# Output and down projections with the tokens stationary, and a residual kept as tokens by channels

### What does this kernel compute?

```python
x = x + merged @ w_out[i]                          # (256,2048) @ (2048,2048)
h = rms_norm(x, norm_ffn_g[i])
u = causal_dwconv(h @ w_up[i], ffn_conv_w[i])
u_g, u_v = jnp.split(u, 2, axis=-1)
x = x + (jax.nn.silu(u_g) * u_v) @ w_down[i]       # (256,5632) @ (5632,2048)
g = jax.nn.sigmoid(rms_norm(x, norm_ple_g[i]) @ w_ple_gate[i])
x = x + g * (p[i] @ w_ple[i])
```

### Which lines change?

The `w_out` and `w_down` chunks use `token_chunk`. The residual lives in `xtok` (tokens by channels); `xT` is only used at the start. Each group of 512 new channels is added into `xtok` (`x_add`), squared on ScalarE with a sum per token (`x_squares`), transposed by TensorE in 8 blocks of 128x128 (`turn_x`), and scaled and split into `h_hi` and `h_lo` (`x_high`, `x_low`). The token sums by folds on VectorE and a matmul with ones are gone, and so are the 32 transposes in the last product.

```diff
+        def turn_x(g, number, busy):
+            wait_taken(pe, number)
+            if busy is not None:
+                pe.wait_ge(unit_split, busy)
+            for j in range(QD):
+                for t in range(TT):
+                    k = QD * g + j
+                    mm = nc.tensor.transpose(turned(g)[:, j, t * P:(t + 1) * P], xtok[:, t, k * P:(k + 1) * P], ident[:])
+            mm.then_inc(x_turned, 1)
...
             elif name == "wout":
                 pe.wait_ge(unit_split, U_M + j // 2 + 1)
-                feature_chunk(c, s, m_hi, m_lo, 2 * j, first, last)
+                token_chunk(c, s, m_hi, m_lo, 2 * j, first, last)
...
-            if c == LAST["ple", 2]:
-                pe.wait_ge(xsum_ready, 4)
-                pe.wait_ge(unit_full, U_P + 1)
-                token_total(fa_flat, sqsum).then_inc(xss, 1)
-        pe.wait_ge(ms_ready, 8)
+            for q in range(4):
+                if c == LAST["wout", q] + 1:
+                    turn_x(q, NUMBER["wout", q], U_X1 + q - 1 if q >= 2 else None)
+        pe.wait_ge(unit_split, U_X1 + 3)
         spread(8, fa_flat, 1)
...
+                    token_chunk(DOWN1 + half * n + j, half, f_hi, f_lo, 2 * j, j == 0, j == n - 1, i, 2 * n)
         up(UP2, PAIRS2, NG_UP2, False)
-        down(DOWN2, K2, NG_DOWN2, U_F + PAIRS1)
+        n = K2 // 2
+        for g in range(4):
+            number = NG_DOWN2 + g
+            wait_taken(pe, number - 2)
+            for j in range(n):
+                if g == 0 and j % 2 == 0:
+                    pe.wait_ge(unit_split, U_F + PAIRS1 + j // 2 + 1)
+                token_chunk(DOWN2 + g * n + j, number % 2, f_hi, f_lo, 2 * j, j == 0, j == n - 1)
+                if g and j == 1:
+                    turn_x(g - 1, number - 1, U_X2 + g - 2 if g >= 3 else None)
...
-                if g == 1 and j < 4:
...
-                    for t in range(TT):
-                        for k in range(QD):
-                            mm = nc.tensor.transpose(dst[:, t, k * P:(k + 1) * P], xT[:, 4 * j + k, t * P:(t + 1) * P], ident[:])
-                    mm.then_inc(x2_turned, 1)
-            if g == 0:
-                pe.wait_ge(xsum_ready, 8)
-                token_total(fa_flat, sqsum).then_inc(xss, 1)
+                if g == 0 and j == 1:
+                    turn_x(3, number - 1, U_X2 + 2)
...
+        def x_squares(g, number):
+            wait_taken(act, number)
+            for t in range(TT):
+                last = A.activation(sqx[:, t, :], xtok[:, t, g * W:(g + 1) * W], ACT.Square, accum_out=small[:, 4 * t + g:4 * t + g + 1])
+            last.then_inc(ssq_ready, 1)
+        def x_high(g, n, gain):
+            act.wait_ge(x_turned, n + 1)
+            for j in range(QD):
+                k = QD * g + j
+                last = A.mul(h_hi[:, k, :], turned(g)[:, j, :], par[:, gain + k:gain + k + 1])
+            last.then_inc(unit_high, 1)
...
+        def x_add(g, last_chunk, number):
+            dve.wait_ge(chunk_used, last_chunk + 1)
+            v = xtok[:, :, g * W:(g + 1) * W]
+            V.tensor_tensor(v, v, tokens(acc[number % 2]), ALU.add).then_inc(taken[number % 2], 1)
+        def x_low(g, u, gain):
+            dve.wait_ge(unit_high, u + 1)
+            for j in range(QD):
+                k = QD * g + j
+                last = V.scalar_tensor_tensor(h_lo[:, k, :], turned(g)[:, j, :], par[:, gain + k:gain + k + 1],
+                                              h_hi[:, k, :].bitcast(F32), ALU.mult, ALU.subtract)
+            last.then_inc(unit_split, 1)
```

More of the change, by code:

```diff
@@ L149, in trunk @@
     h_lo = new("h_lo", [P, KD, S], F32R)
-    xT = new("xT", [P, KD, S])
+    xtok = new("xtok", [P, TT, D])
     full = new("full", [P, 2, QD, S])
@@ L168, in ar @@
         return at(name, shape, dtype, arena + int(kb * KB))
-    xtok = ar("xtok", [P, TT, D], 0)
+    xT = ar("xT", [P, KD, S], 0)
     junk = ar("junk", [P, 4 * TT, W], 48)
@@ L210, in trunk @@
     ptok = ar("ptok", [P, TT, PLE], 76)
-    sqx = ar("sqx", [P, QD, S], 0)
-    sqfold = ar("sqfold", [P, S], 4)
-    sqsum = ar("sqsum", [P, S], 5)
+    sqx = ar("sqx", [P, TT, W], 0)
     upg = ar("upg", [P, QD, 2 + S], 0)
@@ L221, in trunk @@
     ple = ar("ple", [P, TT, D], 68.5)
-    x2tok = ar("x2tok", [P, TT, D], 20.5)
     gt2 = ar("gt2", [P, TT, W], 8.5)
@@ L264, in trunk @@
     p_turned = sem("p_turned")
-    x_new, xsq_ready, xsum_ready, xss = sem("x_new"), sem("xsq_ready"), sem("xsum_ready"), sem("xss")
+    x_turned = sem("x_turned")
     tap_ready, cg_ready, tg_ready = sem("tap_ready"), sem("cg_ready"), sem("tg_ready")
-    x2_turned, x2_taken = sem("x2_turned"), sem("x2_taken")
     r2_ready, pg_ready, out_ready = sem("r2_ready"), sem("pg_ready"), sem("out_ready")
     tile0_sums, tile_gate = sem("tile0_sums"), sem("tile_gate")
-    cv_ready, folded = sem("cv_ready"), sem("folded")
+    cv_ready = sem("cv_ready")
     def unit_dst(u):
@@ L286, in unit_dst, with tokens, turned @@
             return m_hi[:, k:k + 4, :], m_lo[:, k:k + 4, :], 4
-        k = 4 * (u - U_X1)
-        return h_hi[:, k:k + 4, :], h_lo[:, k:k + 4, :], 4
+        raise AssertionError(u)
+    def tokens(a):
+        return a[:].rearrange("p (t j) s -> p t (j s)", t=TT)
+    def turned(g):
+        return (fa if g % 2 == 0 else fb)[:].rearrange("p b (j s) -> p (b j) s", j=2)
     def wait_taken(eng, n):
@@ L717, in up @@
                         feature_chunk(c0 + 8 * part + j, part, h_hi, h_lo, 2 * j, j == 0, j == 7, i, 16)
[L719 to L727, removed]
-        up(UP1, PAIRS1, NG_UP1, True)
-        down(DOWN1, K1, NG_DOWN1, U_F)
-        up(UP2, PAIRS2, NG_UP2, False)
-        down(DOWN2, K2, NG_DOWN2, U_F + PAIRS1)
+        n = K1 // 2
+        up(UP1, PAIRS1, NG_UP1, True)
+        with pe.Fori(0, 2) as i:
+            for half in range(2):
+                pe.wait_ge(taken[half], i + NG_DOWN1 // 2)
+                for j in range(n):
+                    if half == 0 and j % 2 == 0:
+                        pe.wait_ge(unit_split, U_F + j // 2 + 1)
+                    token_chunk(DOWN1 + half * n + j, half, f_hi, f_lo, 2 * j, j == 0, j == n - 1, i, 2 * n)
+        up(UP2, PAIRS2, NG_UP2, False)
+        n = K2 // 2
+        for g in range(4):
+            number = NG_DOWN2 + g
+            wait_taken(pe, number - 2)
+            for j in range(n):
+                if g == 0 and j % 2 == 0:
[3 more added lines that the diff above has]
+                    turn_x(g - 1, number - 1, U_X2 + g - 2 if g >= 3 else None)
         for g in range(4):
@@ L936, in _ @@
                     earlier()
-                    unit(U_X1 + g)
-                if c == LAST["wout", g] + 3:
+                    x_squares(g, NUMBER["wout", g])
+                if c == LAST["wout", g] + 5:
                     earlier()
[L940 to L943, removed]
+                    x_high(g, g, R_FFN)
         def taps0(k, src, dst, col, i, need):
@@ L967, in up @@
                 earlier()
-                unit_to_high(0, full[:, 0, :, :], f_hi[:, bass.ds(i * QD, QD), :], need=i + (u0 + 1))
+                unit_to_high(0, full[:, 0, :, :], f_hi[:, bass.ds(i * QD, QD), :], need=i + (u0 + 1 - 4))
                 for k in range(23, 28):
@@ L981, in _ @@
         n = K2 // 2
[L982 to L992, removed]
+        for c in range(DOWN2 + 12, END + 4):
             if c < END:
                 high(c)
[L995 to L999, removed]
+            if c >= PLEG + 12:
+                earlier()
+            for g in range(4):
+                if c == DOWN2 + n * g + n + 3:
+                    earlier()
+                    x_squares(g, NG_DOWN2 + g)
+                if c == DOWN2 + n * g + n + 4:
+                    earlier()
+                    x_high(g, 4 + g, R_PLE)
             for g in range(3):
@@ L1091, in _, with x_mean @@
             unit(U_H + c)
+        def x_add(g, last_chunk, number):
[9 more added lines that the diff above has]
+            last.then_inc(unit_split, 1)
+        def x_mean(n):
+            dve.wait_ge(ssq_ready, n)
+            step(V.tensor_reduce(ms[:, 0:TT], small[:, 0:4 * TT].rearrange("p (t q) -> p t q", t=TT), AX_X, ALU.add))
+            sync()
+            V.tensor_scalar(ms[:, 0:TT], ms[:, 0:TT], 1.0 / D, EPS, ALU.mult, ALU.add).then_inc(ms_ready, 1)
         def glu():
@@ L1347, in _ @@
                     earlier()
[L1348 to L1367, removed]
+                    x_add(g, LAST["wout", g], NUMBER["wout", g])
+                if c == LAST["wout", g] + 5:
                     earlier()
-                    unit(U_X1 + g)
+                    x_low(g, U_X1 + g, R_FFN)
             if c == UP1 + 1:
                 earlier()
-                dve.wait_ge(xss, 1)
-                V.tensor_scalar(ms[:, 0:TT], fa[:, 0, 0:TT], 1.0 / D, EPS, ALU.mult, ALU.add).then_inc(ms_ready, 1)
+                x_mean(5)
             if c == UP1 + 3:
@@ L1448, in _ @@
                         dve.wait_ge(chunk_used, i * (2 * n) + (DOWN1 + half * n + n))
```

(37 more changed lines are left out.)

### Where does the old version spend its time?

The page is one execution under the profiler, slowest core; times in us unless marked ns, Lnnn a source line. Parts: engine busy times, 40 slices in busy tenths (PEclk is TensorE's granted clock), DMA queues, the critical chain, the costliest instruction groups (busy, mean ns, idle before and its releaser), DMA issues.

```text
span 1654.6 us, 31828 instructions
## 1 busy us (share of the span) xinstructions
PE 1639.9 (99%) x12970; PEld 1605.2 (97%) x12970; DVE 1028.1 (62%) x1203; ACT 750.2 (45%) x869; POOL 31.4 (2%) x53
## 2 busy tenths in 40 slices
PE   7999999999999999999999999999999999999998
PEld 7989998999999999999999999999999999999987
DVE  6599655655566546566576666664446666675754
ACT  5444444434555444444544454443334445444453
POOL 5000000000000000000000000000000000000000
PEclk9999999999999999999999999999999999999999
DMA  7555544555555565555555556555555555555554
GB/s 234 180 178 179 167 152 153 166 166 155 178 163 163 179 185 170 192 179 191 179 173 174 190 184 192 179 185 184 180 188 168 178 190 179 194 177 188 177 182 149
DMA packets 154282, 294.42 MB, mean 178 GB/s; under 512 B 9383, under 2 KB 11795, under 8 KB 154192
## 3 DMA queue, kind: packets, MB, share of 16 engines
q1 hardware_dynamic: 153648, 292.85, 55.1%
q0 software_dynamic: 512, 0.27, 0.1%
q10 hardware_dynamic: 32, 0.01, 0.0%
HBM read 291.00 MB, written 2.10 MB: 177 GB/s over the span
## 4 chain that ended last, share of the span: by engine, by line
PE 99%; DMA 0%; DVE 0%; ACT 0%; SPq 0%; issue 0%; DVEq 0%; ACTq 0%
PE acc L449 29%; PE acc L450 29%; PE acc L451 28%; PE acc L474 3%; PE acc L476 3%; PE acc L475 3%; PE fb L554 1%; DMA xtok<-in_x 0%; PE fa L491 0%; PE fa L508 0%; PE fa L568 0%; PE fb L587 0%; ACT junk L795 0%; PE fb L577 0%; PE fb L508 0%; PE fb L588 0%
## 5 line engine op out<-in xcount | busy, mean ns | idle before, releaser
L1045 DVE TENSOR_TENSOR w_lo<-raw,w_hi 128x1024 fp32r<-128x1024 f32 x550 | 669.6, 1223 | 583.0 <-ACT w_hi L778 582.9
L778 ACT CAST w_hi<-raw 128x1024 fp32r<-128x1024 f32 x550 | 571.0, 1047 | 679.4 <-PE acc L451 604.0
L449 PE MATMUL acc<-h_hi,w_hi 128*128 128x256 f32 x2704 | 769.2, 284 | 3.1 <-DVE h_lo L1051 3.1
L451 PE MATMUL acc<-h_hi,w_lo 128*128 128x256 f32 x2704 | 765.8, 283 | 0.0
L450 PE MATMUL acc<-h_lo,w_hi 128*128 128x256 f32 x2704 | 765.8, 283 | 0.0
L449 PEld LDWEIGHTS acc<-h_hi,w_hi 128*128 128x128 f32 x2704 | 519.7, 192 | 3.7 <-issue 3.3
L450 PEld LDWEIGHTS acc<-h_lo,w_hi 128*128 128x128 f32 x2704 | 519.6, 192 | 0.1
L451 PEld LDWEIGHTS acc<-h_hi,w_lo 128*128 128x128 f32 x2704 | 519.6, 192 | 0.0
L450 PE MATMUL acc<-f_lo,w_hi 128*128 128x256 f32 x704 | 199.2, 283 | 0.0
L451 PE MATMUL acc<-f_hi,w_lo 128*128 128x256 f32 x704 | 198.9, 282 | 0.0
L449 PE MATMUL acc<-f_hi,w_hi 128*128 128x256 f32 x704 | 197.3, 280 | 0.0
(11 more groups left out here) (261 smaller groups left out, 1307.8 us busy)
## 6 DMA issues: line engine op xcount, KB each, us to landing
raw<-in_w_up SPq DMA_DIRECT2D x176, 512.0 KB, 3.5
raw<-in_w_gate SPq DMA_DIRECT2D x96, 512.0 KB, 3.8
raw<-in_w_in SPq DMA_DIRECT2D x90, 512.0 KB, 3.5
raw<-in_w_down SPq DMA_DIRECT2D x88, 512.0 KB, 4.3
raw<-in_w_out SPq DMA_DIRECT2D x32, 512.0 KB, 4.3
raw<-in_w_ple_gate SPq DMA_DIRECT2D x32, 512.0 KB, 4.3
raw<-in_w_moba_out SPq DMA_DIRECT2D x16, 512.0 KB, 3.5
raw<-in_w_conv_out SPq DMA_DIRECT2D x8, 512.0 KB, 3.5
```

Source lines behind the costliest of these rows:

```text
L449: nc.tensor.matmul(dst, stat_hi, mov_hi, start=first, stop=False, skip_group_check=True)
L451: return nc.tensor.matmul(dst, stat_lo, mov_hi, start=False, stop=last, skip_group_check=True)
L778: A.copy(w_hi[:, c % RING, :], raw[:, c % RING, :]).then_inc(chunk_high, 1)
L1045: V.tensor_tensor(w_lo[:, c % RING, :], raw[:, c % RING, :], w_hi[:, c % RING, :].bitcast(F32), ALU.subtract).then_inc(chunk_split, 1)
```

### How fast was the old version?

| what | before |
|---|---|
| time, median of 3 runs | 1655.7 us |
| span of the profiled execution | 1654.6 us |
| TensorE matmuls, busy | 1639.9 us (99%), 12970 instructions |
| VectorE, busy | 1028.1 us (62%) |
| ScalarE, busy | 750.2 us (45%) |
| granted TensorE clock | full in all 40 slices |
| mean DMA rate | 178 GB/s |
| `w_lo` subtraction, 128x1024, VectorE | 1223 ns each, 550 of them |
| `w_hi` copy, 128x1024, ScalarE | 1047 ns each, 550 of them |

### Faster or slower?

Change in run time: -0.19%.

The changed kernel took 1653.3 us (median of 10 runs, 1652.85 to 1655.95), the kernel before 1656.3 us (10 runs, 1655.46 to 1660.16): a ratio of 0.9981, with a 95% interval from 0.9972 to 0.999. It is faster by 3 us, where 14 were forecast, and it lies above the forecast range of 1638 to 1648 us.

The account below looks back on a forecast made before the run. TensorE was taken to bound the kernel where the change acts. From 1655.7 us, less 18.6 (chunks) and 1.0 (token sums), plus 3.6 (transposes) and 1.8 (wait), it predicted 1641.5 us, range 1638 to 1648 us.

Parts of the forecast that it names:

- TensorE bounds the kernel there and stays the bound: In the w_out stretch TensorE was taken as busy all 92 us at the full clock, with the vector engines waiting for it.
- A chunk falls from 2.875 to 2.72 us, 18.6 us over 120 chunks: In 32 + 88 chunks, 512-column matmuls at the last product's pace replace 256-column ones: 0.155 us less each, 18.6 us.
- Four more groups of transposes at 0.90 us, 3.6 us: Eight groups of eight transposes on TensorE where four were, each costing 0.90 us: 3.6 us added.
- The token sums gone, 1 us: Two sums by a matmul with ones go from TensorE, at most 0.5 us each: 1 us less together.
- A new wait of some 2 us at the norm behind `w_out`: Behind w_out the norm's spread waits for the mean, queued on VectorE behind the last quarter's low part: some 2 us late.
- the 1.8 us of the sum: The last term added in the forecast's sum, 1.8 us, beside the likely new wait at the norm behind w_out.
- The transposes stall at each boundary, the strongest way to lose: At eight boundaries transposes wait for the addition and two PSUM tiles, 2 us or more each: about 1658 us; slower given 0.02.

### Why was the prediction wrong?

**TensorE bounds the kernel there and stays the bound: right.** It is busy 99% of the span before and after, and in the two projections it runs at the full clock and waits for no other engine and no DMA.

**A chunk falls from 2.875 to 2.72 us, 18.6 us over 120 chunks: wrong, and this is the step that failed.** The pace of the token form (128 tokens stationary, 512 weight columns moving) was read where it ran, in the last product, and carried to `w_out` and `w_down`. There a chunk took 2.811 us after, against 2.880 before: 120 x 0.069, or 8.3 us, 10.3 us less than the forecast had. The 512-column matmuls start 226.6 ns apart with `h` stationary but 234.3 ns with `m` and `f`. The main cause is where these tiles lie: the pace of a matmul depends on the distance in bytes, modulo 256, between the activation tile and the weight ring, the buffers through which the weight chunks stream. The ring and `h` are 0 apart; the arena, the block of memory in which `m`, `f` and the other temporary activation tiles lie, is 96. With the arena alone moved by 160 bytes, to distance 0, the changed kernel had 226.8 ns on `m` and `f` and took 1643.6 us instead of 1653.3; with every tile moved by 96 bytes, so that the distances stayed, it kept 234.3 ns and 1653.5 us. So at the place that the forecast silently assumed, the changed kernel is 12.8 us below the kernel before, near the forecast of 1641.5 us. The kernel before was not run with the arena at that place; its 256-column matmuls should not gain there, since those on `c` in the changed kernel kept their 120.0 ns.

The pace of the 256-column form depends on the same distance, but not in the same way, so what the change is worth hangs on the place. With the arena 32 bytes up, the kernel took 1650.9 us without the change and 1651.5 with it. With the arena 96 bytes up it took 1633.1 us without and 1642.5 with it (one run), slower by 9 us: 256 columns there start 113.4 ns apart, two of them less than one of 512 columns at 228.9.

The Trainium skill, "TensorE: Matmul & The Clock Gate", section "Back-to-back issue gap", gives N / 2.4 + 2.5 ns at the full clock for the isolated gap of one matmul, by estimate about 109 ns for 256 columns and 216 for 512, and about 131 ns for 512 columns in a stream that also loads weights, as the one here does. The fastest paces here, 113.4 and 226.6 ns, lie above every figure for their width, and the slowest, 120.0 and 234.3, above those of the formula by 11 and 18 ns; the measurements decide. Its section "Step-by-step: what each phase is for" says that weights and moving columns come through two independent read ports of the SBUF, so that loading the next weights takes no bandwidth from the running matmul. A pace that hangs on the distance between the two tiles does not sit well with full independence, but no run here loads weights without moving columns, so whether the two reads meet is open.

**Four more groups of transposes at 0.90 us, 3.6 us: right.** With the slower start of the matmul behind it a group costs 0.87 us, so four cost 3.5 us. Three of the groups moved from the last product, which fell by 2.9 us, into the two projection stages and the norm behind `w_out`.

**The token sums gone, 1 us: right in size.** Each cost 0.44 us in the kernel before, 0.9 us for both; no run took them out alone.

**A new wait of some 2 us at the norm behind `w_out`: right.** TensorE stood idle for 2.07 us, in the order that was reckoned: the `ple` group on ScalarE, the high part, the low part on VectorE, the mean, the power on GpSimd. The gap from the last matmul ahead of the norm to the first behind it grew by 2.3 us, so the 1.8 us of the sum were 0.5 us short. The wait can cost more: in one of six profiled executions with it, that with the arena 32 bytes up, the granted clock was 0.50 for some 3 us right behind it, and the stage there took 1.4 us longer.

**The transposes stall at each boundary, the strongest way to lose: it did not happen.** No wait of over 0.1 us stands before any of the eight groups; the only one that the change brought on TensorE is that at the norm.

With the measured sizes, and 1656.3 us for the kernel before in ten runs, the sum is 1656.3 - 8.3 - 0.9 + 3.5 + 2.3, or 1652.9 us, against 1653.3 measured. In the profiled executions the stretch ahead of `w_out`, which the change leaves as it was, took 0.9 us longer in the kernel after: its granted clock was 0.50 from 265.5 to 268.7 us, and 1.00 there in the kernel before.

### What carries over to other kernels?

A pace from start to start belongs to the pair of tiles that it was read on, not to the instruction's shape: before it is carried to other tiles, compare where both operands start, modulo 256 bytes. Where TensorE is the bound, first move the tiles by 32 bytes at a time and read the pace; here moving `h` by 32 bytes (and what lies behind it by 64) took 23 us off the changed kernel and moving the arena by 96 bytes took 23 us off the one before, both more than the rewriting of two projections. The two moves were not run together. Judge two forms of a product each at its own good place, since a comparison at one accidental place gave 3 us faster, no difference or 9 us slower. And a page whose clock row is all 9 can hide a stretch of some 3 us at half the clock: before a difference of a microsecond or two is explained, read the granted clock in narrow windows.

### What did the runs show of the hardware?

The pace of fp32r matmuls with new weights for each, at the full clock, depends on the distance between the moving and the stationary tile (taken as activations less ring, modulo 256 bytes): 113.4 to 120.0 ns for 256 columns and 226.6 to 234.3 ns for 512. The pace came back after 256 bytes (226.8 ns with the arena there, as with `h` at 0). Distances of 64 and 224 were not tried. Half of it is not a period: distances of 0 and 128 gave 226.8 and 232.4 ns for 512 columns. Moving both tiles together by 96 bytes changed nothing (one run). Of the distances tried, the shortest pace of the two forms lies at different ones (192 for 256 columns, 0 for 512). The distance is not the whole story: at 192 the 256-column matmuls on `a`, a tile of the convolution part, started 116.8 ns apart, and those on `c`, `m` and `f` 113.4. What in the chip makes it so was not found; that reads of the two tiles meet in the memory is a guess.
